# Three small reorderings in a two-block transformer kernel: loads at the start, a copy ahead of a split, the spread of latent roots

### Which function is being tuned?

```python
def _layer(x, mem, ...):
    h = _rmsnorm(x, norm_pre)
    cols = h @ w_in
    ...
    mem_kv = _rmsnorm(mem, norm_mem) @ w_mem_kv      # mk | mv, 256 x 512 each
    ...
    y_m = _memory_branch(xm_q, xm_z, mem_kv)

def mla_mixer(h, w_in, q_norm, kv_norm, w_uq, w_ukv, w_o):
    proj = h @ w_in                                  # 384 | 256 | 32 columns
    c_q = proj[..., :MLA_Q_LORA]
    c_kv = proj[..., MLA_Q_LORA:MLA_Q_LORA + MLA_KV_LORA]
    k_rope = proj[..., MLA_Q_LORA + MLA_KV_LORA:]
    q = (rmsnorm(c_q, q_norm) @ w_uq).reshape(B, S, H, MLA_NOPE + MLA_ROPE)
    kv = (rmsnorm(c_kv, kv_norm) @ w_ukv).reshape(B, S, H, MLA_NOPE + MLA_V)
    ...
```

### What was edited?

Four edits. At the start the identity (with the other first constants) is loaded through ScalarE's queue, and the first quarter of the first weight tile through SyncE's, behind the memory's second half. Before the first product there are three idle products instead of two. ScalarE's step of mv1 (the split of xmq1's weights) moves behind the copy of the memory values' first half. In the latent attention the two diagonals of x's roots are written before the wait for the latents' mean squares, and the spread moves from the middle of the third query tile to the end of the second.

```diff
@@ -1682,9 +1682,8 @@
         def _(sp):
 
             sp.dma_start(norm_src["mem"][:, 0, :], A["mem"][:, 0, :]).then_inc(mem_here[0], 16)
-            sp.dma_start(con[:, 0:CON["upto"]], A["con"][:, 0:CON["upto"]]).then_inc(ident_here, 16)
             sp.dma_start(norm_src["mem"][:, 1, :], A["mem"][:, 1, :]).then_inc(mem_here[1], 16)
-            for b in range(1, 4):
+            for b in range(4):
                 c = slice(512 * b, 512 * b + 512)
                 sp.dma_start(raw[0][:, c], A["stream"][0, :, c]).then_inc(raw_here[0] if b == 3 else first_here[b], 16)
             for b, here in enumerate((second_here, raw_here[1])):
@@ -1748,12 +1747,16 @@
             pool_late_root(pool, ch, "f0")
 
             pool_both_norms(pool, ch, "mx0")
+            root_here(pool, "mx0")
+            for t in range(TT):
+                nc.gpsimd.tensor_scalar(m_diag[:, t, :], ident, norm_rs["mx0"][:, t:t + 1], 1.0, ALU.mult, ALU.mult)\
+                    .then_inc(ml_diag, 1)
             pool.wait_ge(ml_ms, 2)
             nc.gpsimd.tensor_tensor(m_rs, m_ms, power[:, 0:4], ALU.pow).then_inc(ml_rs, 1)
             pool.wait_ge(ml_rs, 1)
-            for n, root in enumerate([norm_rs["mx0"][:, t:t + 1] for t in range(TT)]
-                                     + [m_rs[:, TT + t:TT + t + 1] for t in range(TT)]):
-                nc.gpsimd.tensor_scalar(m_diag[:, n, :], ident, root, 1.0, ALU.mult, ALU.mult).then_inc(ml_diag, 1)
+            for t in range(TT):
+                nc.gpsimd.tensor_scalar(m_diag[:, TT + t, :], ident, m_rs[:, TT + t:TT + t + 1], 1.0, ALU.mult, ALU.mult)\
+                    .then_inc(ml_diag, 1)
             pool.wait_ge(ml_kr, 1)
             pool.dma_start(mk_[64:96, :, :], rep(mlc["kr"][64:96, S:2 * S], MLA_H)).then_inc(ml_krd, 16)
             pool_late_root(pool, ch, "f1")
@@ -1804,7 +1807,7 @@
                 act_late_turn(act, norm, range(4, KC))
                 act_norm(act, norm, (1,))
 
-            act.dma_start(raw[0][:, 0:512], A["stream"][0, :, 0:512]).then_inc(first_here[0], 16)
+            act.dma_start(con[:, 0:CON["upto"]], A["con"][:, 0:CON["upto"]]).then_inc(ident_here, 16)
             act_norm(act, "mem", (0,))
             act.wait_ge(ident_here, 16)
             for b in range(4):
@@ -1828,12 +1831,12 @@
             act_step(act, "mv0")
             act_late_root(act, "mem")
             act_turn(act, "pre")
-            act_step(act, "mv1")
             root_here(act, "mem")
             for t in range(TT):
                 if t == 0:
                     half_here(act, "mv0")
                 else:
+                    act_step(act, "mv1")
                     act.wait_ge(w_used, TILE["mv1"] + 1)
                 bank_read(f"mv{t}", nc.scalar.activation(as3(xm["v"], TT)[:, t, :], pair_bank("mv0", t)[:, :], ACT.Copy,
                                                          scale=norm_rs["mem"][:, t:t + 1]))
@@ -2598,7 +2601,7 @@
                         last = nc.tensor.transpose(ps[b][:, at:at + P], norm_src["mem"][:, t, P * c:P * c + P], ident)
                     if t == TT - 1:
                         last.then_inc(turned, 1)
-            pe_idle_products(sw["k"][:, 0:P], sw["k"][:, 256:512], 2)
+            pe_idle_products(sw["k"][:, 0:P], sw["k"][:, 256:512], 3)
             w, out_ = slot(0, KC, CW), ps[bank_of("mk0")]
             for k in range(KC):
                 if k % 2 == 0:
@@ -2860,11 +2863,6 @@
                         last = by_feature(ps[2 * (j % 2) + b][:, S * c:S * c + S], slot(t, 3, 512), P * (2 * b + c),
                                           C_, 3)
                     last.then_inc(w_used if b else ml_q, 1)
-                    if j == 2 and b == 0:
-                        pe.wait_ge(ml_diag, 4)
-                        for n in range(4):
-                            last = nc.tensor.matmul(pair(ps[7], n), ones, m_diag[:, n, :], start=True, stop=True)
-                        last.then_inc(ml_spread, 1)
                     if j == 0:
                         pe.wait_ge(ml_chigh, 3)
                         chunks = (range(3), range(3, 5))[b]
@@ -2875,6 +2873,11 @@
                                                         ones[:, 0:1], start=c == chunks[0], stop=c == chunks[-1])
                         if b:
                             last.then_inc(ml_sum, 1)
+                if j == 1:
+                    pe.wait_ge(ml_diag, 4)
+                    for n in range(4):
+                        last = nc.tensor.matmul(pair(ps[7], n), ones, m_diag[:, n, :], start=True, stop=True)
+                    last.then_inc(ml_spread, 1)
             wait_bank(pe, "mlain2")
             pe.wait_ge(ml_ms, 2)
             pe.wait_ge(ml_rows, 1)
```

### What did one profiled run look like?

How to read it: one execution, slowest core, us unless ns; L and a number is a source line. 1 busy time by engine, 2 the same in 40 slices (tenths; PEclk the granted TensorE clock), 3 DMA queues, 4 the chain that set the end, 5 groups by cost and what they waited for, 6 DMA issues and landing times.

```text
span 1420.9 us, 23046 instructions
## 1 busy us (share of the span) xinstructions
PE 1404.9 (99%) x8942; PEld 1271.7 (90%) x8942; DVE 924.9 (65%) x1341; ACT 741.4 (52%) x1008; POOL 64.6 (5%) x89
## 2 busy tenths in 40 slices
PE   8999999999999999999999999999999999999998
PEld 7989999999988888898888888888889999888886
DVE  5555787675666655778666666656657578666656
ACT  6556663344355444557654445544445258554454
POOL 2000010010010000010120000100000000200000
PEclk9999999999999999999999999999999999999999
DMA  8544441255535555461375555755555400555552
GB/s 314 191 146 148 153 145 60 90 195 188 193 142 198 196 184 200 161 205 64 131 268 200 199 183 178 242 203 177 181 202 180 148 31 2 181 205 191 190 194 89
DMA packets 34774, 239.69 MB, mean 169 GB/s; under 512 B 3914, under 2 KB 4058, under 8 KB 6928
## 3 DMA queue, kind: packets, MB, share of 16 engines
q1 hardware_dynamic: 32832, 231.26, 47.2%
q0 software_dynamic: 1440, 6.67, 1.4%
q10 hardware_dynamic: 432, 0.79, 0.1%
HBM read 237.10 MB, written 1.08 MB: 168 GB/s over the span
## 4 chain that ended last, share of the span: by engine, by line
PE 95%; DVE 2%; ACT 1%; issue 1%; DMA 0%; POOL 0%; SPq 0%; POOLq 0%; ACTq 0%; DVEq 0%
PE ps L715 22%; PE ps L685 16%; PE ps L687 16%; PE ps L686 15%; PE ps L723 11%; PE ps L942 3%; PE ps L965 2%; PE ps L952 1%; PE ps L1229 1%; PE ps L2759 1%; PE ps L2767 1%; PE ps L624 1%; PE ps L2771 1%; PE ps L2935 1%; PE ps L806 1%
## 5 line engine op out<-in xcount | busy, mean ns | idle before, releaser
L392 DVE TENSOR_TENSOR low<-raw,high 128x2048 fp32r<-128x2048 f32 (+2 forms) x194 | 440.0, 2270 | 207.7 <-ACT high L386 205.4
L386 ACT ACTIVATE high<-raw 128x2048 fp32r<-128x2048 f32 (+1 forms) x197 | 372.2, 1891 | 45.2 <-PE ps L687 40.8
L715 PE MATMUL ps<-nt,high 128*128 128x512 f32 x1344 | 320.0, 390 | 0.0
L715 PEld LDWEIGHTS ps<-nt,high 128*128 128x128 f32 x1344 | 249.2, 188 | 50.7 <-issue 0.9
L685 PE MATMUL ps<-nt,high 128*128 128x256 f32 x656 | 187.0, 285 | 0.6 <-issue 0.6
L686 PE MATMUL ps<-nt,high 128*128 128x256 f32 x656 | 185.6, 283 | 0.0
L687 PE MATMUL ps<-nt,low 128*128 128x256 f32 x656 | 185.6, 283 | 0.0
L723 PEld LDWEIGHTS ps<-nt,low 128*128 128x128 f32 x1344 | 167.1, 192 | 3.4
L723 PE MATMUL ps<-nt,low 128*128 128x256 f32 x1344 | 168.1, 283 | 0.0
L685 PEld LDWEIGHTS ps<-nt,high 128*128 128x128 f32 x656 | 125.8, 192 | 1.0 <-issue 1.0
L686 PEld LDWEIGHTS ps<-nt,high 128*128 128x128 f32 x656 | 125.9, 192 | 0.0
(11 more groups left out here) (403 smaller groups left out, 2187.5 us busy)
## 6 DMA issues: line engine op xcount, KB each, us to landing
raw<-in_stream SPq DMA_DIRECT2D x215, 1024.0 KB, 4.8
late<-in_w POOLq DMA_DIRECT2D x1, 2048.0 KB, 9.5
scr<-bias_by_distance POOLq DMA_DIRECT2D x1, 2048.0 KB, 13.0
scr<-in_mem SPq DMA_DIRECT2D x2, 512.0 KB, 5.4
raw<-in_stream SPq DMA_DIRECT2D x2, 512.0 KB, 7.7
x<-in_x SPq DMA_DIRECT2D x1, 1024.0 KB, 8.1
raw<-in_stream SPq DMA_DIRECT2D x3, 256.0 KB, 6.6
con<-in_con SPq DMA_DIRECT2D x1, 592.0 KB, 8.9
```

Of the source, the lines that this page charges most:

```text
L386: nc.scalar.activation(high[t % SLOTS][:, 0:n], raw[t % SLOTS][:, 0:n], ACT.Copy).then_inc(w_high, 1)
L392: nc.vector.tensor_tensor(low[t % SLOTS][:, 0:n], raw[t % SLOTS][:, 0:n], high[t % SLOTS][:, 0:n].bitcast(F32), ALU.subtract).then_inc(w_l ...
L715: last = nc.tensor.matmul(r3(bank, 2), w[:, k, P * j:P * j + P], nt[:, :, k, :], start=first and k == 0, stop=not first and k == KC - 1, s ...
```

### How long did it take before?

| what | us |
|---|---|
| median of three runs | 1423.98 |
| profiled execution, its own time | 1422.69 |
| its span | 1420.9 |
| TensorE busy in it | 1404.9 (99%) |
| VectorE, ScalarE, GpSimd busy | 924.9, 741.4, 64.6 |
| TensorE's waits from 0 to 70: zeroed tile; first low part; identity; memory | 1.7; 1.1; 0.7; 0.5 |
| TensorE's waits from 600 to 670 | 1.9 |
| transfer rate from 6 to 12, from 12 to 28 | 385 GB/s, 355 GB/s |

### What happened to the run time?

Change in run time: -0.26%.

Over ten executions of each, the kernel after took 1419.34 us (1418.99 to 1419.98) and the kernel before 1422.71 us (1422.35 to 1424.16). The ratio is 0.9974, with a 95% interval of 0.9964 to 0.9984: 3.4 us less. The ten of before include the three whose median stands ahead of the prediction.

The account below looks back on a forecast made before the run. TensorE, busy for 99% of the span at a granted clock of 1.00, was taken as the limit, so only its idle time counted: 0.6 + 0.6 + 1.4 = 2.6 us less, giving 1421.4 us, range 1420.2 to 1423.3.

Parts of the forecast that it names:

- Start: At the kernel's start, fewer bytes ahead of the memory's second half, issued sooner, save 0.6 us of transfer.
- Memory values: At 35.53 us, copying the values' first half before ScalarE's split frees TensorE's bank sooner: minus 0.6 us.
- Latent roots: In the latent attention, VectorE's product starts at 629.4, then works without a gap; TensorE's 1.9 us wait shrinks by 1.4 us.
- No give-back: Near 28.5 us, a weight tile's landing may set the pace and take back some of the start's gain; no size.

### Why was the prediction wrong?

The main cause of the outcome is the spread's new place in TensorE's order. Alone it made the kernel 1.6 us faster (1421.55 beside 1423.12), with x's diagonals written ahead 2.1 us (1421.06). The whole change brought 3.4 us (1419.34 beside 1422.71), or 3.8 beside the 1423.12 of that other set of runs. The new place takes away a stretch of 1.9 us in which TensorE stood for the last rotation of the queries, and with it a fall of TensorE's clock that followed that stretch in some executions. The rest is the start (0.90 us) and the values' copy (0.77 us), as the traces have them.

The forecast was 1421.4 us, 2.6 us less, in a range from 1420.2 to 1423.3. Measured were 1419.34 us, below the range, and a change of 0.26%, where the forecast had thought one within 0.2% the likeliest. It found the three places and why TensorE stood at each. What failed is a step in the third, that VectorE works without a gap, and the time from which the sum was taken off.

- **Start, forecast 0.6 us.** The mechanism held: with 0.26 MB fewer bytes ahead of it, the memory's second half no longer held up the transposes. The size came out larger: the first real product came at 9.75 instead of 10.65, 0.90 us; but it started anywhere from 10.57 to 11.08 in five profiles of kernels with the old start, so one profile can't tell 0.6 from 0.90. With the start alone it came at 9.96. With the first weight quarter moved but the identity left in its old queue the transposes ended at 8.02 instead of 8.71, but the product came at 10.35 only: ScalarE, which splits the quarter, waited 0.54 us for it to land. The third idle product cost nothing; TensorE still waited 0.6 us behind it. The Trainium skill, "DMA: Bandwidth & Descriptors", section "Issuing engines are not separate DMA queues", says that loads begun on several engines share the same DMA engines and that this saves only the time of issuing; the 0.47 us by which the second half was issued sooner (1.19 instead of 1.66; the forecast had 0.45) agrees in kind, but no run here holds the bytes fixed and moves the identity alone.
- **Memory values, forecast 0.6 us.** Right in mechanism, that TensorE waits for the values' copy to free its bank: with the copy alone put ahead of the split, the product that needs the bank came at 35.29 instead of 36.14, 0.68 us after the one ahead of it, which is the usual pace. The size was read from the idle time that the profile lists, 0.61 us; from start to start the wait was 0.77.
- **Latent roots, forecast 1.4 us.** Here a step failed: that VectorE works without a gap from its product of latents and roots, at 630.80, to the last rotation, so that only its wait of 1.4 us before that product counts. It had a second gap. At 632.67 it had waited 0.46 us for ScalarE's split, which stood behind the copy of the spread in ScalarE's order. The earlier spread brought that split forward by more than 2 us, so both gaps closed and VectorE came 1.9 us sooner. The product itself moved by the 1.4 us that was forecast. Of TensorE's wait for the last rotation, listed as 1.9 us and 2.10 from start to start, 0.30 was left. With the latent edits alone the way to that rotation was 1.8 us shorter (583.41 us instead of 585.22). The missed term is a second path through another engine.
- **No give-back.** That a weight tile's landing near 28.5 would take back some of the start's gain did not happen: the landing moved too (ScalarE's split that waits for it started at 27.70 instead of 28.55), and the kernel with the start alone was still 0.67 us ahead at 643.
- **The base.** The 2.6 us were taken from 1423.98, the median of three runs, while the profiled execution beside it had taken 1422.69. Over ten runs, those three among them, the kernel before took 1422.71. From that base the same sum gives 1420.1. Of the 2.1 us between 1421.4 and 1419.34 the base makes 1.3 and the short sum 0.8; so the larger part of the miss is the base, which is no step about the kernel, and with the better base 1419.34 would still lie 0.8 us lower than forecast.

Why the same kernel has times 1.3 us apart could be shown in part. In three profiles of kernels that keep the wait of 1.9 us the granted clock (the share of 2.4 GHz at which TensorE ran) fell to about 0.5 behind it, 1.2 GHz instead of 2.4; in the profile of the kernel before, with the same wait, it did not. Worked out from the traces, as the span less the start of VectorE's first key copy:

| kernel | listed wait, us | lowest granted clock of 2 us, 642 to 650 | from the copy to the end, us |
|---|---|---|---|
| before | 1.9 | 1.00 | 777.05 |
| start alone | 1.9 | 0.53 | 778.6 |
| values alone | 1.9 | 0.50 | 778.55 |
| quarter moved alone | 1.9 | 0.50 | 778.6 |
| wait filled with idle products | 0.6 | 1.00 | 777.0 |
| after | none | 1.00 | 777.1 |

With both edits in the latent attention alone it is 777.0, with the spread's place alone 777.1, at a clock of 1.00. The fall costs 1.5 us.

The runs that were not profiled say the same. Each of them has a mean granted clock over its span. Of 33 runs of the kernel before, the 23 up to 1423.55 us had 0.999 and the ten from 1423.90 up had 0.998; their medians are 1422.86 and 1424.33, again 1.5 us apart. With the latent edits alone the nine of 11 runs at 0.999 had a median of 1420.98, 1.9 us under 1422.86. This mean alone proves no fall in the middle: it takes in the last few us too, in which TensorE has ended its work and the clock falls at no cost (0.50 from 1418 on in the kernel before), and three of the ten runs of the whole change had 0.998, at 1419.36 to 1419.53.

With the wait filled to 0.6 us by idle products the longest of 11 runs was 1423.62, where 8 of 21 runs of the kernel before took longer, up to 1425.18. The Trainium skill, "TensorE: Matmul & The Clock Gate", section "What's actually happening", has an idle array's clock gated to 1.2 GHz and a busy one's at 2.4; the 0.50 behind the idle stretch is the lower of the two.

So the latent edits took away some 1.8 us wherever it was looked at, and 1.5 us more from those executions in which the clock would have fallen. That the three runs behind the 1423.98 (1423.8 to 1424.14) were such executions fits their size but is only argued, as none of them was profiled and no clock of theirs is on record. What decides whether the clock falls in a given execution stays open; no run separates it.

### What carries over to other kernels?

When an instruction is moved, follow every engine that waits for it, not only the nearest consumer: here the copy of a small bank also held up a split that another engine needed next. An idle stretch of TensorE, here of 1.9 us, can be worth more than its length, as the clock fell behind it in some executions; it showed as a spread of the times (2.5 us over 33 runs, 0.9 without it) and not in the one profile taken before the change. Take the base of a forecast from as many runs as there are, the profiled one among them, and read a wait from start to start of the matmuls around it.

### What did the hardware show beside that?

- The granted clock behind one and the same idle stretch of 1.9 us was 1.00 in one profile and 0.50 to 0.53 at its lowest in three others; the kernel lost 1.5 us by it. By rows of half a us it fell only when TensorE was at work again, some 0.2, 0.8 and 1.3 us after the product that ended the stretch (643.07, 643.30, 643.83). None of the four profiles of kernels whose listed wait there was 0.6 us or none had it.
- The first real product, with the same loads in the same order, started anywhere from 10.57 to 11.08 us in five profiles.
- A product can wait without a line in the list of waits: 0.42 us from start to start where 0.12 is the pace, behind the last rotation in the kernel after, as the listed idle time starts at the modelled end of the matmul ahead.
